# Decode attention moved forward among the units of a hybrid decoder step

## What was changed

- Key pages are scored two at a time behind every second unit from unit 52 (before: one a unit from 71). The first four gathers are issued at step 48 of the recurrence's 64 (before: step 60); pages 4 and 5 still follow the recurrence's end.
- The exponentials, the turned probabilities and the value pages follow in the rest stage: probabilities from unit 71, value pages two behind every second unit from unit 80. Eight of them come before the GLU stage, eight within its first seven units; the new tokens' values come at unit 6 of the branch projection.
- Value pages use six buffers of which two are key buffers, and the probabilities lie elsewhere. The preparation of the queries on VectorE moves from gate unit 5 to gate unit 2. PSUM banks of the small pieces are renamed.

```diff
-CQ_STEP = 6
+PREP_STEP, CQ_STEP = 2, 6
 NEAR_STEP = 19
 K_OUT_AT = 20
 PAIR_STEP, PAIR_EACH, PAIR_TURN = 7, 4, 4
-DEC_STEP = N_REST - N_PAGES - 1
+DEC_STEP = 52
 Y_STEP = REST_ORDER.index(("x", UD - 1)) + 2
-PROB_STEP = 2
+NEW_AT, EXP_AT, PROB_AT, PROB_EACH = 16, 17, 19, 2
+VAL_AT = 28
+GLU_BANK, VAL_BANK = 6, 4
 V_NEW_STEP = 3
 DEC_GROUPS = N_PAGES // 4
 K_RING, V_RING = 4, 6
-VAL_STEP = 12
+V_PAGES = (0, 1, 4, 5, 6, 7)
+VAL_STEP = 6
...
-    slot = [i % K_RING for i in range(N_PAGES)] + [i % V_RING for i in range(N_PAGES)]
+    slot = [i % K_RING for i in range(N_PAGES)] + [V_PAGES[i % V_RING] for i in range(N_PAGES)]
     before = [max((j for j in range(i) if slot[j] == slot[i]), default=None) for i in range(2 * N_PAGES)]
-    return slot, before, [slot[:i + 1].count(slot[i]) for i in range(2 * N_PAGES)]
+    signal = [s if s < V_RING else s - K_RING for s in slot]
+    return slot, before, signal, [signal[:i + 1].count(signal[i]) for i in range(2 * N_PAGES)]
...
-    prob_d = at("prob_d", [P, N_PAGES, ROWS], F32, o_v + 8192)
+    prob_d = at("prob_d", [P, N_PAGES, ROWS], F32, o_past_ring + 2 * SLOT)
...
-                if t == OWN_P - 4:
+                if t == OWN_P - 16:
...
-            for i in range(K_RING + 2, N_PAGES + K_RING):
+            for i in range(K_RING + 2, N_PAGES + 2):
                 gather(i)
             pool.wait_ge(s_used, u_rest("x", UD - 1) + 1)
-            for i in range(N_PAGES + K_RING, N_PAGES + V_RING):
-                gather(i)
-
-            for i in range(N_PAGES + V_RING, 2 * N_PAGES):
+            for i in range(N_PAGES + 2, 2 * N_PAGES):
...
+                if i == DEC_STEP + EXP_AT:
+                    act.wait_ge(s_dmax, 1)
+                    act.activation(scores[:, :], scores[:, :], ACT.Exp, bias=dec_stat[:, 1:2], accum_out=dec_sum[:, 0:1])
+                    act.activation(new_sc[:, 1, :], new_sc[:, 0, :], ACT.Exp, bias=dec_stat[:, 1:2],
+                                   accum_out=dec_sum[:, 1:2]).then_inc(s_dex, 1)
+                b, at_b = divmod(i - DEC_STEP - PROB_AT, PROB_EACH)
+                if at_b == 0 and 0 <= b < DEC_GROUPS:
+                    act.wait_ge(s_dtr, b + 1)
+                    act.activation(prob_d[:, 4 * b:4 * b + 4, :].rearrange("p a n -> p (a n)"), ps[:, DEC_BANK, :],
+                                   ACT.Copy).then_inc(s_dpc, 1)
+                if at_b == 0 and b == DEC_GROUPS:
+                    act.wait_ge(s_dtr, b + 1)
+                    act.activation(new_pt[:, :], ps[0:DEC_SEQ, DEC_BANK, 0:ROWS], ACT.Copy).then_inc(s_npt, 1)
...
+            def decode_values(p):
+
+                i = N_PAGES + p
+                if p < N_PAGES:
+
+                    pe.wait_ge(s_dpc, p // 4 + 1)
+                    pe.wait_ge(s_page[page_signal[i]], 16 * page_times[i])
+                for h in range(HEADS):
+                    r, cols = slice(32 * (h % 4), 32 * (h % 4) + 32), slice(h * P, (h + 1) * P)
+                    stationary, values = (prob_d[:, p, r], page[page_slot[i]][:, cols]) if p < N_PAGES else \
+                        (new_pt[:, r], v_new[:, cols])
+                    mm = pe.matmul(ps[r, VAL_BANK, (h // 4) * P:(h // 4 + 1) * P], stationary, values, start=p == 0 and h < 4,
+                                   stop=p == N_PAGES, skip_group_check=True)
+                mm.then_inc(s_pgu if p < N_PAGES else s_pv, 1)
+
+            def turn_probs(b):
+
+                if b:
+                    pe.wait_ge(s_dpc, b)
+                else:
+                    pe.wait_ge(s_dex, 1)
+                if b == DEC_GROUPS:
+                    pe.transpose(ps[0:DEC_SEQ, DEC_BANK, 0:ROWS], new_sc[:, 1, :], ident[:, :]).then_inc(s_dtr, 1)
+                    return
+                for p in range(4):
+                    mm = pe.transpose(ps[:, DEC_BANK, p * P:(p + 1) * P], scores[:, (4 * b + p) * P:(4 * b + p + 1) * P],
+                                      ident[:, :])
+                mm.then_inc(s_dtr, 1)
 
             def sum_y(t):
 
@@ -1594,64 +1634,33 @@
                 if Y_STEP <= i < Y_STEP + 2:
                     for t in range(4 * (i - Y_STEP), 4 * (i - Y_STEP) + 4):
                         sum_y(t)
-                if 0 <= i - DEC_STEP < N_PAGES:
-                    decode_scores(i - DEC_STEP)
-            new_scores()
+                at_i = i - DEC_STEP
+                if 0 <= at_i < N_PAGES and at_i % 2 == 0:
+                    decode_scores(at_i)
+                    decode_scores(at_i + 1)
+                if at_i == NEW_AT:
+                    new_scores()
+                b, at_b = divmod(at_i - PROB_AT, PROB_EACH)
+                if at_b == 0 and 0 <= b <= DEC_GROUPS:
+                    turn_probs(b)
+                if at_i >= VAL_AT and at_i % 2 == 0:
+                    decode_values(at_i - VAL_AT)
+                    decode_values(at_i - VAL_AT + 1)
+            first_value = (N_REST - DEC_STEP - VAL_AT + 1) // 2 * 2
...
-                    pe.wait_ge(s_vl, KD)
+                    pe.wait_ge(s_yal, len(V_BANKS))
                 product(pe, U_GLU + n, t, tiles(y1_hi), tiles(y1_lo), j, UH)
...
+                if n % 2 == 0 and first_value + n < N_PAGES:
+                    decode_values(first_value + n)
+                    decode_values(first_value + n + 1)
...
-                if n <= VAL_STEP:
-                    decode_values(4 + n)
...
-                gr, at_i = divmod(i - DEC_STEP + 2, 4)
+                gr, at_i = divmod(i - DEC_STEP + 3, 4)
...
-                if at_i == 3 and 0 <= gr < DEC_GROUPS:
+                if at_i == 2 and 0 <= gr < DEC_GROUPS:
...
+                if i == DEC_STEP + NEW_AT:
+                    eng.wait_ge(s_dsc, 1)
+                    dve(eng, eng.scalar_tensor_tensor(new_sc[:, 0, :], ps[:, DEC_BANK, 0:DEC_SEQ], c_row[:, HEADS // 2:], mask_s[:, :],
+                                                      ALU.add, ALU.add))
+                    dve(eng, eng.tensor_reduce(dec_max[:, DEC_GROUPS:DEC_GROUPS + 1], new_sc[:, 0, :], AX_X, ALU.max))
+                    dve(eng, eng.tensor_reduce(dec_stat[:, 0:1], dec_max[:, :], AX_X, ALU.max))
+                    dve(eng, eng.tensor_scalar(dec_stat[:, 1:2], dec_stat[:, 0:1], -1.0, None, ALU.mult))
+                    eng.sem_inc(s_dmax, 1)
+                if i == DEC_STEP + EXP_AT + 1:
+                    eng.wait_ge(s_dex, 1)
+                    add(dec_stat[:, 2:3], dec_sum[:, 0:1], dec_sum[:, 1:2])
+                    eng.reciprocal(dec_stat[:, 3:4], dec_stat[:, 2:3]).then_inc(s_drec, 1)
...
-                if k == CQ_STEP - 1:
+                if k == PREP_STEP:
```

More of the change, by code:

```diff
@@ L369, in build @@
     page += [in_x(f"page{i}", [P, HEADS * P]) for i in range(2, K_RING)]
-    page += [at(f"page{i}", [P, HEADS * P], F32, o_v + (i - K_RING) * HEADS * P * 4) for i in range(K_RING, V_RING)]
+    page += [at(f"page{i}", [P, HEADS * P], F32, o_v + (i - K_RING) * HEADS * P * 4) for i in range(K_RING, 2 * K_RING)]
     mask_p = at("mask_p", [P, SEQ], F32, o_bs)
@@ L433, in build @@
     first_ahead, ahead = units_ahead(hi_before)
-    page_slot, page_before, page_times = page_ring()
+    page_slot, page_before, page_signal, page_times = page_ring()
     ps = nc.alloc_psum_tensor("ps", [P, 8, 512], F32)
@@ L896, in gather @@
                                         bass.IndirectOffsetOnAxis(ap=idx[:, i % N_PAGES:i % N_PAGES + 1], axis=0))\
-                    .then_inc(s_page[page_slot[i]], 16)
+                    .then_inc(s_page[page_signal[i]], 16)
             step.also(pool.tensor_copy(coef[:, 0, 0, :], a_bar[:, 0, :]))
@@ L1141, in _ @@
                 act.activation(ya_hi[:, heads, 0:OWN_P], sums[:, :, 0:OWN_P], ACT.Copy).then_inc(s_yah, 1)
[L1142 to L1145, removed]
             def glu_gate(t):
@@ L1150, in glu_gate @@
                 for k in range(4 * t, 4 * t + 4):
-                    act.activation(sig[:, k, :], ps[:, 4 + t, (k % 4) * OWN:(k % 4 + 1) * OWN], ACT.Sigmoid,
+                    act.activation(sig[:, k, :], ps[:, GLU_BANK + t, (k % 4) * OWN:(k % 4 + 1) * OWN], ACT.Sigmoid,
                                    bias=vecs[:, V_BGLU + k:V_BGLU + k + 1]).then_inc(s_sig, 1)
@@ L1163, in _ @@
                     glu_gate(0)
[L1164 to L1170, removed]
                 if n == V_NEW_STEP:
@@ L1178, in _ @@
                     act.wait_ge(s_vtr, 1)
-                    act.activation(v_new[:, :].rearrange("p (a n) -> p a n", a=2), ps[0:DEC_SEQ, 4:6, :], ACT.Copy)\
+                    act.activation(v_new[:, :].rearrange("p (a n) -> p a n", a=2), ps[0:DEC_SEQ, GLU_BANK:GLU_BANK + 2, :], ACT.Copy)\
                        .then_inc(s_vnew, 1)
@@ L1184, in _ @@
                     act.wait_ge(s_drec, 1)
-                    act.activation(o_rows[:, :, :].rearrange("p g d -> p (g d)"), ps[:, 2, 0:2 * P], ACT.Copy,
+                    act.activation(o_rows[:, :, :].rearrange("p g d -> p (g d)"), ps[:, VAL_BANK, 0:2 * P], ACT.Copy,
```

(25 more changed lines are left out.)

## The program it belongs to

```python
def fox_sample(q, k, v, logf, k_past, v_past, logf_past):
    lp = logf_past.astype(jnp.float32)
    r_past = (lax.cumsum(lp, axis=1, reverse=True) - lp).transpose(0, 2, 1)
    c_new = lax.cumsum(logf, axis=1).transpose(0, 2, 1)
    s_past = (jnp.einsum('bqhd,bkhd->bhqk', q, k_past).astype(jnp.float32) * scale
              + r_past[:, :, None, :] + c_new[:, :, :, None])
    s_new = (jnp.einsum('bqhd,bkhd->bhqk', q, k).astype(jnp.float32) * scale
             + c_new[:, :, :, None] - c_new[:, :, None, :])
    s_new = jnp.where(causal, s_new, NEG_INF)
    p = jax.nn.softmax(jnp.concatenate([s_past, s_new], axis=-1), axis=-1)
    return (jnp.einsum('bhqk,bkhd->bqhd', p[..., :n_past], v_past)
            + jnp.einsum('bhqk,bkhd->bqhd', p[..., n_past:], v))
# k_past = cache_k[page_table], v_past = cache_v[page_table]: 16 pages of 128 tokens, 8 heads x 128
```

## Baseline

| | us |
|---|---|
| median of 3 runs | 1088.46 |
| lowest, highest | 1084.61, 1137.36 |
| the profiled execution, its time | 1084.82 |
| its span on the slowest core | 1082.7 |
| spans of the 8 cores | 1074.6 to 1082.8 |

### One profiled run, no edit

The page is one execution under the profiler, slowest core; times in us unless marked ns, Lnnn a source line. Parts: engine busy times, 40 slices in busy tenths (PEclk is TensorE's granted clock), DMA queues, the critical chain, the costliest instruction groups (busy, mean ns, idle before and its releaser), DMA issues.

```text
span 1082.7 us, 15624 instructions; the slowest of 8 cores (1074.6 to 1082.8 us)
## 1 busy us (share of the span) xinstructions
PE 1017.3 (94%) x5978; PEld 680.3 (63%) x5978; DVE 794.3 (73%) x1005; ACT 622.9 (58%) x776; POOL 312.3 (29%) x507
## 2 busy tenths in 40 slices
PE   6989999999889999989887998999999999999998
PEld 4769999999635778756644564554444544444444
DVE  5986666785669756645655987888887878878776
ACT  6633333442547544534664777776667767767665
POOL 2592344217699888822240000000000000000000
PEclk9999999999969999989999999999999999999999
DMA  9555223012478666688999999999999999999996
GB/s 277 185 178 184 79 66 111 21 42 87 147 258 260 207 226 217 220 292 257 309 342 312 321 328 341 326 338 331 328 339 324 339 328 330 337 329 335 334 326 242
DMA packets 79769, 274.79 MB, mean 254 GB/s; under 512 B 10172, under 2 KB 10340, under 8 KB 78988
## 3 DMA queue, kind: packets, MB, share of 16 engines
q1 hardware_dynamic: 74384, 255.59, 71.4%
q0 software_dynamic: 5168, 17.94, 5.2%
q10 hardware_dynamic: 144, 0.28, 0.1%
HBM read 272.59 MB, written 1.18 MB: 253 GB/s over the span
## 4 chain that ended last, share of the span: by engine, by line
PE 51%; DMA 26%; DVE 14%; ACT 6%; issue 3%; SPq 0%; ACTq 0%; DVEq 0%
PE ps L522 15%; DMA w_raw<-w_up 13%; DMA w_raw<-w_down 9%; PE ps L512 8%; DVE w_lo L498 7%; PE ps L508 7%; PE ps L509 6%; ACT w_hi L483 4%; DMA page<-cache_v,idx 2%; PE ps L1490 1%; PE ps L1491 1%; PE ps L1495 1%; DMA x_raw<-x_t 1%; PE ps L1308 1%; PE ps L1520 1%
## 5 line engine op out<-in xcount | busy, mean ns | idle before, releaser
L498 DVE TENSOR_TENSOR w_lo<-w_raw,w_hi 128x1024 fp32r<-128x1024 f32 x464 | 571.3, 1246 | 181.1 <-ACT w_hi L483 176.2
L483 ACT ACTIVATE w_hi<-w_raw 128x1024 fp32r<-128x1024 f32 x464 | 487.0, 1058 | 292.3 <-PE ps L522 78.1
L508 PE MATMUL ps<-w_hi,x_hi 128*68 128x512 f32 x352 | 140.1, 398 | 3.0 <-ACT w_hi L483 2.2
L509 PE MATMUL ps<-w_hi,x_lo 128*68 128x512 f32 x352 | 138.5, 393 | 0.0
L512 PE MATMUL ps<-w_lo,x_hi 128*68 128x512 f32 x352 | 115.0, 408 | 5.9 <-DVE w_lo L498 1.9
L522 PE MATMUL ps<-xn_hi,w_hi 128*128 128x258 f32 x512 | 109.4, 296 | 10.1 <-ACT xn_hi L947 10.1
L522 PE MATMUL ps<-xn_lo,w_hi 128*128 128x258 f32 x512 | 105.9, 289 | 0.4 <-DVE xn_lo L1829 0.2
L522 PEld LDWEIGHTS ps<-xn_hi,w_hi 128*128 128x128 f32 x512 | 82.4, 195 | 13.4 <-issue 11.0
L522 PEld LDWEIGHTS ps<-xn_lo,w_hi 128*128 128x128 f32 x512 | 81.5, 194 | 1.2 <-DVE xn_lo L1829 1.2
L512 PEld LDWEIGHTS ps<-w_lo,x_hi 128*68 128x68 f32 x352 | 40.8, 138 | 63.1 <-DVE w_lo L498 50.4
L508 PEld LDWEIGHTS ps<-w_hi,x_hi 128*68 128x68 f32 x352 | 48.5, 138 | 46.5 <-ACT w_hi L483 14.8
(11 more groups left out here) (400 smaller groups left out, 1488.8 us busy)
## 6 DMA issues: line engine op xcount, KB each, us to landing
w_raw<-w_up SPq DMA_DIRECT2D x176, 512.0 KB, 12.4
w_raw<-w_down SPq DMA_DIRECT2D x88, 512.0 KB, 12.5
w_raw<-w_gate SPq DMA_DIRECT2D x64, 512.0 KB, 5.3
w_raw<-w_kvu SPq DMA_DIRECT2D x48, 512.0 KB, 4.6
w_raw<-w_out SPq DMA_DIRECT2D x32, 512.0 KB, 8.2
w_raw<-w_q SPq DMA_DIRECT2D x16, 512.0 KB, 5.9
w_raw<-w_br_ssm SPq DMA_DIRECT2D x16, 512.0 KB, 10.1
w_raw<-w_br_att SPq DMA_DIRECT2D x16, 512.0 KB, 6.6
```

The lines of the kernel that those rows point to most:

```text
L483: act.activation(w_hi[hi_slot[n]][:, :], w_raw[s][:, :], ACT.Copy).then_inc(s_hi, 1)
L498: eng.tensor_tensor(w_lo[s][:, :], w_raw[s][:, :], w_hi[hi_slot[n]][:, :].bitcast(F32), ALU.subtract)\
L508: pe.matmul(out, hi(KU * j + kt), whi[:, cols], start=j == 0 and kt == 0, stop=False)
L509: pe.matmul(out, lo(KU * j + kt), whi[:, cols], start=False, stop=False)
```

## A guess before measuring

TensorE was taken to bound the rest stage up to 521 us, and DMA the kernel behind it. 1084.8 + 44.5 - 16.5 = 1113 us, rounded down to 1112 us for a quicker recurrence; range 1094 to 1124 us.

## Measured

Slower: a run takes 3.5% more time than it did.

The changed kernel takes 1125.28 us (median of 4 runs, 1122.37 to 1125.66). Against the kernel before the ratio is 1.0354, with a 95% interval of 1.033 to 1.0377: slower by 3.5%. The profiled execution took 1125.66 us.

A forecast was written before the change was run, and what follows sets the result against it.

The forecast's parts named there:

- Step 1, the stands: Ahead of the GLU, TensorE waits for key pages 19 us at unit 52, then 17 us; unit 57 starts 41 us later.
- Step 2, the work between unit 57 and the GLU: Before the GLU, six pages already scored save 3.5 us; turned probabilities and eight value pages add an estimated 7 us.
- Step 3, what DMA gives back: From the GLU on, eight value pages taken earlier save 12.5 us and less waiting and catching up 4 us, together 16.5 us.
- The way that the time might have stayed low: Recurrence well ahead or slack in TensorE's order: both stands short, DMA gain less 4 us of page work, 1074 us.

## Looking back

### Why the direction was forecast and the size was not

**The main cause.** In the stage ahead of the GLU TensorE works through 88 units of weights, in one fixed order with all its other work. The change puts its first key scores behind unit 52, which it reaches at 411 us, but GpSimd issues the gathers of those pages only at step 48 of its recurrence, at 425.5 us, and pages 4 and 5 only behind its last step, at 456.6 us. So TensorE stood for 17.3 + 2.5 us and for 11.4 + 1.3 us, waiting for key pages. With nothing changed but the moments of the key gathers, the kernel took 1093.7 instead of 1125.3 us; beside the kernel before that is 0.7 instead of 3.5% slower. So some 31 of the 38 us come from the gathers' place in GpSimd's order. With only the second stand removed it took 1114.4 us. The key scores alone, moved forward in the kernel before, cost 26 us with a single long stand of 24.3 us.

**Step 1, the stands: right.** The prediction had unit 52 at 411 us and step 48 near 422.5 us, and from these stands of 19 and 17 us and unit 57 starting at 460.5 us. Measured: 19.8 and 12.7 us of waits, and unit 57 at 464.2 us. The second stand is shorter because TensorE reached it later, at 449.3 us instead of the forecast 443; the pages came when they were expected, at 460.8 us.

**Step 2, the work between unit 57 and the GLU: this failed.** The prediction took this stretch over from the kernel before (103.3 us), took off 3.5 us for scores already made and added an estimated 7 us for the turned probabilities and eight value pages. That gives 106.8 us; measured are 120.4 us, 13.6 us more. The estimate named work and no waits. For the work it was right: TensorE's busy time in this stretch rose from 97.4 to 101.3 us, 3.9 us where 3.5 were forecast. Its idle time rose from 5.9 to 19.1 us, so 13.2 of the missing 13.6 us are waits. By what ended them, the waits are 1.9 us for the evicted scores, 2.4 for a key page, 2.7 for ScalarE's exponentials, 4.7 for gates_b (2.2 before), 2.4 that the profile calls issue, and 5.1 for ya_lo, the low part of the attention output, which the change makes TensorE wait for ahead of the GLU. One of them by its row, the turn of the first probabilities behind ScalarE's exponentials:

```profile
522.06 1.11 PE L1590 MATMUL ps<-ident,scores 128*128 128x128 f32 x4 [2.69 <-ACT new_sc L1118]
```

The clock is no further term beside these: its mean in this stretch was 0.93 before and 0.90 after, and what it cost the matmuls is within the 3.9 us. Not each of the waits costs the kernel its length. In the kernel with early gathers, the one for ya_lo was put off: the GLU started 6.2 us earlier and the rest took 5.6 us longer (medians over the cores), TensorE waited for value pages instead, and the time stayed the same (1.006 against 1.0049 of the kernel before).

**Step 3, what DMA gives back: right.** The prediction had 12.5 us for eight value pages taken ahead of the GLU and 4 us for the catching up behind the page waits, 16.5 us in all. Measured from the GLU's first matmul to the end: 559.8 us before and 539.1 us after on the slowest core, 20.7 us, and 554.5 and 536.3 us in the median over the cores, 18.2 us. It hardly hangs on how late TensorE comes: with the key gathers issued early, the GLU started 25.6 instead of 55.4 us late (medians over the cores), and 17.6 us came back. With the key scores alone moved forward and no value page, it was some 3 us. So most of it goes with the value pages and the probabilities that moved with them.

**The sum.** On the slowest core, 44.5 us at unit 57 (forecast 41), + 17.1 us up to the GLU (forecast 3.5), - 20.7 us (forecast 16.5) = 40.9 us, which is 1123.7 - 1082.8. The larger give-back hid some 4 us of what the first two terms lacked, which is luck. The forecast of 1112 us stopped at 28 us, less 1 us by rounding, and its range, up to 1124 us, ended 1 us short of the measured 1125.3. The range left too little room for step 2, the one term that no row carried.

**The way that the time might have stayed low** named in the prediction was that both stands be short. The run with the stands nearly gone tells what that is worth: not 1074 us, but 1093.7 us, still 0.7% slower than before (1.0043 to 1.01), and 0.5% with the last pair of gathers timed better (1.0025 to 1.0072). In this last run the GLU still started 21.6 us later than before, and 18.5 us came back behind it (medians over the cores). So even without the stands the moved decode work, its waits included, uses up ahead of the GLU what the earlier value pages give back behind it. Which part of it costs the rest is not shown. With the wait for ya_lo put off, the earlier start of the GLU was worth nothing, and the DMA engines were busy there (share 0.99 in 520 to 560 us); so DMA time lost ahead of the GLU may count as much as TensorE's.

**The clock.** The granted clock was 1.00 in the 15.8 us ahead of a stand of 5 us, 0.59 over the stand and the 20 us behind it, and 1.00 again from 489.6 us on (in the run with the key gathers inside the recurrence); the two levels are 1.2 and 2.4 GHz, and the 512-column matmuls took 0.63 instead of 0.39 us. By the Trainium skill (TensorE: Matmul & The Clock Gate, section "HAM oscillation — how this bites in real kernels") in a kernel measured there each wait for DMA throttled the array, and the next batch of matmuls started cold. The trace agrees on the fall: 1.00 ahead of the stand, 0.59 with and behind it.

The clock explains little of the 31 us, though. Between the changed kernel and the one with early gathers, waits for key pages fell by 28.3 us and the time by 31.6 us. The sums over the windows from unit 46 to the GLU, of the changed kernel and then of the one with early gathers, show TensorE busy for nearly the same time, 136.7 and 135.2 us, in 189.6 and 158.5 us:

```profile
sum 189.60, PE 136.74 PEld 104.64 DVE 76.47 ACT 65.52 POOL 81.70; mean PE 27.35 PEld 20.93 DVE 15.29 ACT 13.10 POOL 16.34
sum 158.50, PE 135.16 PEld 103.90 DVE 77.62 ACT 65.46 POOL 87.56; mean PE 27.03 PEld 20.78 DVE 15.52 ACT 13.09 POOL 17.51
```

So idle time, and hardly slower matmuls, separates the two. What the half clock costs in either of them stays open. With the last pair of gathers earlier still, the waits for key pages fell by some 3 us (median over the cores) and the time by 2 to 2.5 us, which is within the noise.

**The recurrence's pace.** A step of GpSimd's recurrence took 1.42 us while VectorE was idle (416.7 to 425.1 us of the changed kernel), and single operations rose from 0.36 to 1.23 us beside VectorE's w_lo, which reads two SBUF operands. By the Trainium skill (GPSIMD Engine Reference, section "1. Specifications") the two engines share their SBUF interfaces and contend when a VectorE instruction has two SBUF inputs. The trace of before agrees:

```profile
439.83 4.05 DVE L498 TENSOR_TENSOR w_lo<-w_raw,w_hi 128x1024 fp32r<-128x1024 f32 x3
```

```profile
440.12 1.23 POOL L866 TENSOR_TENSOR hs<-h_t,hs 128x64 f32<-128x64 f32 x1
...
444.15 0.36 POOL L866 TENSOR_TENSOR hs<-h_t,hs 128x64 f32<-128x64 f32 x1
```

The fast one falls between two of VectorE's groups (439.83 to 443.88, and from 444.80). In the first stand VectorE was busy for only 2.7 of 19.0 us and the recurrence ran at its fast pace of 1.42 us a step, which kept the stands from being longer.

### What to carry to other kernels

When a consumer is moved forward, find where its loads are issued, on which engine and behind what, and compare that moment with the one at which the consumer will now arrive; a gather that sits in the order of a long serial loop is as late as the loop. Price moved work with its waits in the new place (an exponential, an eviction, a bank that another engine must free) and not by its matmuls alone, and leave room for that in the range. Where a later stage is bound by DMA, bytes brought ahead of it are worth about their transfer time (here some 18 us came back behind the start of the GLU, forecast 16.5), but it is a gain only if less than that is lost ahead of it.

### What the runs showed that was not expected

- Behind a stand of 5 us TensorE's granted clock stayed at the lower level for some 20 us of nearly unbroken matmuls (469.8 to 489.6 us, matmuls of 0.63 us), far longer than the stand itself.
- In units 72 to 75 the DMA engines fell to 85 GB/s and a share of 0.24 (522.8 to 541.5 us) although the next stage was bound by DMA. Before, the same units moved 288 GB/s (459.3 to 477.5 us), of which key pages were some 115 GB/s, an estimate: four gathers of 524 KB were issued in these 18.2 us. The value pages can't take their place: GpSimd waited 49.7 us for the last x unit, whose operands lie where four of their six buffers are.
